# Products of the unit matrix on TensorE ahead of four stages of an encoder layer

**Trace summary.** The page is one execution under the profiler, slowest core; times in us unless marked ns, Lnnn a source line. Parts: engine busy times, 40 slices in busy tenths (PEclk is TensorE's granted clock), DMA queues, the critical chain, the costliest instruction groups (busy, mean ns, idle before and its releaser), DMA issues.

```text
span 2002.2 us, 25117 instructions
## 1 busy us (share of the span) xinstructions
PE 1859.7 (93%) x9286; PEld 1449.9 (72%) x9286; DVE 1424.9 (71%) x1431; ACT 1200.3 (60%) x1323; POOL 333.2 (17%) x220
## 2 busy tenths in 40 slices
PE   5999999969998869839999999999999999999996
PEld 5989777848887868627777777777777777777774
DVE  4564211127665662369999999999999999999996
ACT  4225665634433321237777777777777777777776
POOL 1224111135542230040110000011001100010010
PEclk9999999979999889969999999999999999999998
DMA  5332121155012734269999999999999999999994
GB/s 186 105 86 81 54 86 65 40 159 135 23 50 82 254 121 179 103 215 369 361 373 393 376 375 379 388 377 371 383 381 380 372 390 371 374 379 388 377 355 184
DMA packets 239240, 506.51 MB, mean 253 GB/s; under 512 B 20929, under 2 KB 55593, under 8 KB 239112
## 3 DMA queue, kind: packets, MB, share of 16 engines
q1 hardware_dynamic: 228488, 484.63, 66.8%
q0 software_dynamic: 10688, 21.03, 4.4%
HBM read 474.64 MB, written 31.41 MB: 253 GB/s over the span
## 4 chain that ended last, share of the span: by engine, by line
PE 54%; DVE 0%; ACT 0%; issue 0%; DMA 0%; POOL 0%; POOLq 0%; DVEq 0%; ACTq 0%
PE bank L244 18%; PE bank L246 18%; PE bank L245 18%; PE bank L2032 2%; DMA gathered<-ffn_rows,slots_next 0%; ACT we_hi L2090 0%; DVE we_lo L2165 0%; POOL out L2023 0%; DVE w_ring L2246 0%; ACT L2106 0%; DVE expert_out L2230 0%; DVE w_ring L2251 0%; ACT w_ring L2150 0%; DVE hidden L2187 0%; DVE gate_silu L2183 0%
## 5 line engine op out<-in xcount | busy, mean ns | idle before, releaser
L2165 DVE TENSOR_TENSOR we_lo<-w_ring,we_hi 128x2048 fp32r<-128x2048 f32 x380 | 860.6, 2288 | 78.0 <-ACT we_hi L2090 73.3
L2090 ACT ACTIVATE we_hi<-w_ring 128x2048 fp32r<-128x2048 f32 x380 | 724.4, 1914 | 97.6 <-PE bank L246 97.4
L244 PE MATMUL bank<-we_hi,gathered_turned_hi 128*100 128x512 f32 x1024 | 406.9, 397 | 1.4 <-DVE gathered_turned_lo L2169 1.4
L246 PE MATMUL bank<-we_hi,gathered_turned_lo 128*100 128x512 f32 x1024 | 403.2, 394 | 0.0
L245 PE MATMUL bank<-we_lo,gathered_turned_hi 128*100 128x512 f32 x1024 | 402.5, 393 | 0.0
L246 PEld LDWEIGHTS bank<-we_hi,gathered_turned_lo 128*100 128x100 f32 x1024 | 168.5, 165 | 69.6
L244 PEld LDWEIGHTS bank<-we_hi,gathered_turned_hi 128*100 128x100 f32 x1024 | 168.8, 165 | 65.7 <-issue 1.7
L245 PEld LDWEIGHTS bank<-we_lo,gathered_turned_hi 128*100 128x100 f32 x1024 | 168.5, 165 | 65.2
L244 PE MATMUL bank<-normed_hi,w_hi 128*128 128x400 f32 x544 | 199.3, 366 | 11.4 <-ACT gate_sig L635 6.9
L244 PE MATMUL bank<-we_hi,hidden_turned_hi 128*100 128x512 f32 x512 | 204.2, 399 | 0.0
L245 PE MATMUL bank<-we_lo,hidden_turned_hi 128*100 128x512 f32 x512 | 201.6, 394 | 0.0
(11 more groups left out here) (296 smaller groups left out, 2619.3 us busy)
## 6 DMA issues: line engine op xcount, KB each, us to landing
w_ring<-in_w_exp_gate SPq DMA_DIRECT2D x64, 2048.0 KB, 14.0
w_ring<-in_w_exp_up SPq DMA_DIRECT2D x64, 2048.0 KB, 13.7
w_ring<-in_w_exp_down SPq DMA_DIRECT2D x64, 2048.0 KB, 15.5
w_raw<-in_w_in SPq DMA_DIRECT2D x68, 256.0 KB, 4.2
gate_rows<-gate_sig SPq DMA_DIRECT2D x16, 400.0 KB, 2.5
sig_pair<-gate_rows SPq DMA_DIRECT2D x8, 800.0 KB, 5.0
hy_conv_rows<-u_conv SPq DMA_DIRECT2D x12, 400.5 KB, 3.1
w_out<-in_w_out SPq DMA_DIRECT2D x8, 512.0 KB, 7.6
```

Source lines behind the costliest of these rows:

```text
L244: nc.tensor.matmul(out, whi, xhi, start=first, stop=False)
L246: return nc.tensor.matmul(out, wlo, xhi, start=False, stop=last)
L2090: act.activation(whi[(2 * k + half) % 4][:, :], ring[k % RING][:, half * HC:(half + 1) * HC], ACT.Copy).then_inc(w_hi, 1)
L2165: nc.vector.tensor_tensor(wlo[u][:, :], ring[k % RING][:, half * HC:(half + 1) * HC], whi[u][:, :].bitcast(F32), ALU.subtract).then_inc(w_ ...
```

**Starting point.**

| what | value |
|---|---|
| median of three runs | 2004.21 us |
| the profiled execution: own time, span | 2004.04 us, 2002.2 us |
| mean granted clock of TensorE | 0.967 |
| busy: TensorE, VectorE, ScalarE, GpSimd | 93%, 71%, 60%, 17% |
| hyena: first instruction of any engine in the stage; first matmul | 428.8 us; 437.13 us |
| merge: the same | 651.9 us; 656.23 us |
| route: the same | 736.35 us; 744.95 us |
| experts: the same (the matmul is a transpose of gathered rows) | 875.96 us; 881.78 us |

**Reference program.**

```python
h = concat([meta, x])                                   # per sequence
n = rmsnorm(h)
q, k, v, hy, g_a, g_h = split(n @ w_in)
a = window_attention(rope(q), rope(k), v, sink)
y = hyena(hy, filter_spectra(L))                        # two long convolutions by FFT of 2L
h = h + (sigmoid(g_a) * (a @ w_attn_up) + sigmoid(g_h) * (y @ w_hyena_up)) @ w_out
t = rmsnorm(h)
g, idx = top_k(softmax(t @ w_router).T, cap)            # 16 experts, 66 + 34 rows for each
xe = t[idx]
hid = silu(xe @ w_gate) * (xe @ w_up)                   # 1024 -> 2048
h = h.at[idx].add((hid @ w_down) * g)                   # 2048 -> 1024
out = rmsnorm(h) without the meta rows
```

**Modification.** A helper issues `n` float32 products of the unit matrix with itself into bank 7, which nobody reads. TensorE runs 24, 14, 40 and 18 of them at the start of the hyena, merge, route and experts stages, ahead of its first wait there. No other engine's program changes.

```diff
+def idle_products(nc, g, bank, n):
+    for _ in range(n):
+        nc.tensor.matmul(g.ps[bank][:, 0:P], g.ident[:, :], g.ident[:, :], start=True, stop=True)
 
 # stage_hyena, TensorE
+            idle_products(nc, g, 7, 24)
             for st in steps:
 ...
 # stage_merge, TensorE
+            idle_products(nc, g, 7, 14)
             for i in range(NW):
                 c, q = divmod(i, 2)
                 pe.wait_ge(wh, i + 1)
                 pe.wait_ge(wl, i + 1)
 ...
 # stage_route, TensorE
+            idle_products(nc, g, 7, 40)
             pe.wait_ge(cin, 32)
             product(0, 0)
 ...
 # stage_experts, TensorE
+            idle_products(nc, g, 7, 18)
             pe.wait_ge(gath, 16)
             turn("x", 0, 0)
```

**Predicted.** The prediction took TensorE, busy for 93% of the span, to bound the kernel, with a low clock after four holes. Merge 1.3, experts 1.8, route 0.3 and hyena 1.5 us sum to about 4.9 us: 1999.3 us, range 1995.0 to 2004.8.

**After the run.** Change in run time: -0.16%.

The changed kernel takes 1999.45 us (median of 19 runs, 1994.94 to 2002.66), the kernel before in the same comparison 2002.06 us (19 runs, 1998.19 to 2007.25). The ratio is 0.9984, with a 95% interval of 0.9977 to 0.9991: about 3.2 us less (1.8 to 4.6). The profiled execution after is the fastest of its 19 (1994.94 us, span 1993.2 us), that of before had 2004.04 us; so the stages have to be compared one by one, and not the two spans.

What follows compares the result with a forecast made beforehand.

Steps and rivals of the forecast that it cites:

- The products raise the clock, and their price: All four holes: products may lift the clock before operands arrive; 0.22 us each at high clock, 0.43 us at low.
- the row it used: The filter's float32 products: two calls of 400 columns in four instructions, 1.55 us, the basis for the product's price.
- Merge: Head of merge: 14 matmuls at half the pause save 2.1 us, less 0.8 us of overrun: 1.3 us.
- Experts: Head of experts: about 11 matmuls at 0.23 instead of 0.43 us save 2.1 us, less a small overrun: 1.8 us.
- Route: Head of route: products overrun by about 2 us and the first product waits anyway, so only 0.3 us is left.
- The forecast's other reason: Head of route: the first product in any case waits for the low parts until 750.8 us.
- Hyena: Hyena, 437 to 449 us: faster clock mostly moves the wait to GpSimd, gaps may lower it again; saves 1.5 us.
- three outcomes: Whole kernel's time: faster by over 0.2% (chance 0.54), within 0.2% (0.37), slower by over 0.2% (0.09).

**Why the prediction was right in the main and wrong in one term.**

The main cause of the outcome, 3.2 us less by a ratio of 0.9984 (0.9977 to 0.9991), is TensorE's clock at the head of the experts stage and, second, of the merge stage. With the products ahead of these two stages alone the kernel took 0.9981 of its time before (0.9973 to 0.9990), ahead of experts alone 0.9986 (0.9977 to 0.9995), ahead of hyena and route alone 1.0004 (0.9994 to 1.0014). With only four products in each hole, which end before the clock has risen, it took 0.9999: it is the clock, and not the mere presence of work at the start of a stage.

- **The products raise the clock, and their price.** The forecast put one product at 0.22 us at the high clock and 0.43 us at the low one, from two float32 products of the filter, and the four groups at 7.5, 5.2, 10.8 and 6.1 us. Measured: 7.2, 5.7, 10.8 and 6.2 us. This held, though the row it used gives 0.25 us for the high clock (half of 1.55 us, for 128 of 400 columns); the traces show 0.22 and 0.43 us.
- **Merge: 1.3 us forecast, 1.05 us measured.** The stage's passes took 2.19 us less (forecast 2.1), but the products overran the hole by 1.14 us (forecast 0.8).
- **Experts: 1.8 us forecast, 2.67 us measured.** The first passes took 2.26 us less (forecast 2.1). The rest was left out of the sum: the transposes of the gathered rows at the head also run at the high clock, 0.85 us instead of 1.60 us, and outweigh the overrun, so the first pass comes 0.41 us sooner after the end of route. The stage then runs at TensorE's pace (before, it was busy for all of the 1060 us from 900 to 1960 us): its long stretch was 1093.6 us after and 1094.5 us before, and the gain reached the end.
- **Route: 0.3 us forecast, 0.26 us measured.** The overrun of 1.98 us met a gain of 2.24 us on the first 24 passes. The overrun, forecast at about 2 us, explains this alone. The forecast's other reason, that the first product waits for the low parts of the weights in any case, did not show: after the change it ran without a gap, as the last low part was ready at 745.07 us, some 1.0 us ahead of the passes that use it. By these times it would have been waited for, had the products not overrun by 2 us (an estimate). So the 0.3 us held for one of its two reasons only. The products were of next to no use here.
- **Hyena: 1.5 us forecast, none shown.** This is the step that failed: "the faster clock mostly moves the wait there, and gaps may lower it again: 1.5 us". It named both effects and still left a gain over. With the products ahead of hyena and route alone the kernel took 1.0004 of its time before, and the interval leaves at most 1.2 us to the two together, where 1.8 us was forecast. In the trace after, the clock fell to 1.2 GHz some 2 us after the stage's first matmul, without a gap in the passes. The eighteen first passes took 6.4 instead of 7.7 us, and what they saved turned into a wait for VectorE's rest of the taps, 2.49 us instead of 0.75 us; in the trace with hyena's and route's products alone the wait was 1.13 us, and 0.7 us of the saving was left there. But the length of the head goes with whether the clock, once it has risen, falls again later on, and that differs between executions: without any products in hyena the head took 37.3, 39.6 and 39.6 us in three traces, with PEclk 1.00, 0.70 and 0.71 in its second 12 us; with the 24 products it took 37.8 and 39.1 us, with PEclk 0.98 and 0.86. The Trainium skill, in "TensorE: Matmul & The Clock Gate", Part 1 on the clock gate, says that one kernel's count of slow matmuls at its start differs from run to run. These three traces show such a difference in the midst of a kernel, worth 2.4 us. So the 1.85 us by which the head was shorter in the trace after cannot be put down to the change. A gain of under a microsecond in hyena stays possible; it wasn't isolated further.

The terms that the runs bear out add up to 1.05 + 0.26 + 2.67 = 4.0 us, inside the measured 1.8 to 4.6 us, where the forecast had 4.9 us. The forecast time of 1999.3 us is nearer to the measured 1999.45 us than the reasoning earned: it started from 2004.21 us, and the kernel before had 2002.06 us over the 19 runs. Of its three outcomes it held a time more than 0.2% lower to be the likeliest (0.54); the measured 0.16% lies within 0.2%, to which it gave 0.37, though the interval (0.09 to 0.23%) reaches beyond.

**What to carry to other kernels.**

Fill the idle time ahead of a stage with unused products where three things hold: the stage is TensorE's to its end, its first passes are seen to stay at the high clock, and nothing else is waited for in them. Count the products so that they end when the operands land: in two of the four holes the overrun ate half of the gain (merge, 1.1 of 2.2 us) or nearly all of it (route, 2.0 of 2.2 us). A saving at the head of a pipeline that starts up by waiting on other engines can turn into a wait a few microseconds later, as in hyena (2.49 instead of 0.75 us). And one trace of each kernel is not enough where the clock's course differs between executions: hyena's head, the same instructions without any products, differed by 2.4 us.

**What the runs showed of the hardware.**

TensorE can be busy without a gap and still run at 1.2 GHz. In hyena before the change, the passes of L1199 and L1200 followed one another from 437.13 to 444.81 us, 7.7 us, with PEclk at 0.50 throughout; after the change the clock fell from 1.00 to 0.50 in the midst of the same passes, some 2 us after the first. In experts a wait of 1.52 us behind the transposes left the clock at 1.00. The unit products start 0.21 us apart (two for each product) at the low clock, and the clock rose 3.7 us after the first of them in hyena and 4.9 us in merge.

The same wait can end in either level. Near the end of experts TensorE waited 2.49 us for VectorE both in the kernel before and in the one with merge's and experts' products alone; the four transposes behind it took 0.90 us in the first and 0.53 us in the second. The busy digit of a profile does not tell at which level a stretch ran; the granted clock of the row does.
